# A conditioning vector of a decoder trunk requested and multiplied later

## What was changed

Vector 2's first half is requested behind unit 11's load and its second behind unit 12's (both were requested behind unit 4's), and it is multiplied behind units 11 and 12 (was 9 and 10). Vector 3 is requested behind units 16 and 17 (was 15 and 16) and multiplied behind 16 and 17 (was 15 and 16). Vector 4 is still requested behind 21 and 22, and multiplied behind 21 and 22 (was 20 and 21). Nothing else is touched.

```diff
-    AFTER = {2: 9, 3: 15, 4: 20, 5: 26, 9: 57, 10: 65, 12: 85, 13: 93, 14: 101}
+    AFTER = {2: 11, 3: 16, 4: 21, 5: 26, 9: 57, 10: 65, 12: 85, 13: 93, 14: 101}
     FIRST_HALF = {AFTER[a]: a for a in AFTER}
 
-    LOAD_BEHIND = {2: (4, 4), 3: (15, 16), 4: (21, 22), 5: (26, 27), 6: (32, 33), 7: (38, 38), 8: (46, 46),
+    LOAD_BEHIND = {2: (11, 12), 3: (16, 17), 4: (21, 22), 5: (26, 27), 6: (32, 33), 7: (38, 38), 8: (46, 46),
                    9: (50, 51), 10: (63, 64), 11: (71, 72), 12: (82, 83), 13: (91, 92), 14: (99, 100), 15: (107, 108),
                    16: (116, 116), 17: (124, 124)}
```

## The program it belongs to

```python
D_MODEL, DEPTH, N_MOD, D_FF = 1024, 2, 9, 2688
def layer(x, c, ...):
    mod = (silu(c) @ w_ada + b_ada).reshape(B, N_MOD, D_MODEL)      # nine conditioning vectors
    s1, sc1, g1, s2, sc2, g2, s3, sc3, g3 = [mod[:, k] for k in range(N_MOD)]
    h = x * (1 + sc1) + s1
    gate, up = split(h @ ffn1_wgu)
    x = layer_norm(ALPHA * x + 0.5 * (1 + g1) * ((silu(gate) * up) @ ffn1_wdown))
    h = x * (1 + sc2) + s2
    ...            # mixer: h @ w_in, pooling and a linear recurrence, @ w_out
    x = layer_norm(ALPHA * x + (1 + g2) * mix)
    h = x * (1 + sc3) + s3
    ...            # second feed-forward block, as the first, with g3
    return x
```

## The kernel as it stood

| | before |
|---|---|
| time, median of 3 runs | 1011.27 us (1010.67 to 1011.83) |
| profiled execution, span | 1008.6 us |
| TensorE (PE) busy | 985.5 us, 98% |
| VectorE (DVE) busy | 611.9 us, 61% |
| ScalarE (ACT) busy | 450.6 us, 45% |
| GpSimd (POOL) busy | 103.9 us, 10% |
| DMA | 235.67 MB, mean 234 GB/s |
| mean granted TensorE clock | 0.995 |

### Its profile

One profiled execution on the slowest core, in us unless ns is written; L12 is line 12 of the kernel. 1 busy time (PEld: TensorE's weight loads), 2 busy tenths in 40 slices (PEclk: granted clock), 3 DMA queues, 4 the chain that ended last, 5 costly groups with the idle time before them and its releaser, 6 DMA issues. The chain is left out here.

```text
span 1008.6 us, 19823 instructions
## 1 busy us (share of the span) xinstructions
PE 985.5 (98%) x8624; PEld 936.9 (93%) x8624; DVE 611.9 (61%) x929; ACT 450.6 (45%) x546; POOL 103.9 (10%) x160
## 2 busy tenths in 40 slices
PE   6989999999999999999999999999999999999996
PEld 5889999998988999999989999999998899999996
DVE  2546455557897765454567645455689866555464
ACT  2334343334685545342345434333468554444341
POOL 1140000000310430000005000000030034000000
PEclk9999999999999999999999999999999999999998
DMA  9998878876649897867677797859554867765731
GB/s 329 349 298 227 291 218 295 318 257 232 226 141 321 239 300 208 283 209 284 208 199 251 212 323 194 302 168 323 190 199 148 297 180 202 193 191 164 225 111 44
DMA packets 261361, 235.67 MB, mean 234 GB/s; under 512 B 7647, under 2 KB 239193, under 8 KB 261258
## 3 DMA queue, kind: packets, MB, share of 16 engines
q1 hardware_dynamic: 258896, 230.71, 72.3%
q0 software_dynamic: 2080, 3.58, 1.2%
q10 hardware_dynamic: 298, 0.10, 0.0%
HBM read 233.11 MB, written 1.78 MB: 233 GB/s over the span
## 5 line engine op out<-in xcount | busy, mean ns | idle before, releaser
L524 PE MATMUL bank<-m_hi,w_hi 128*128 128x264 f32 x1664 | 476.5, 286 | 6.6 <-DVE w_lo L1090 5.9
L525 PE MATMUL bank<-m_lo,w_hi 128*128 128x264 f32 x1664 | 472.6, 284 | 0.0
L526 PE MATMUL bank<-m_hi,w_lo 128*128 128x264 f32 x1664 | 472.1, 284 | 0.0
L1090 DVE TENSOR_TENSOR w_lo<-raw,w_hi 128x2048 fp32r<-128x2048 f32 (+3 forms) x154 | 333.9, 2169 | 214.3 <-ACT w_hi L863 213.7
L863 ACT ACTIVATE w_hi<-raw 128x2048 fp32r<-128x2048 f32 (+2 forms) x152 | 272.3, 1793 | 181.5 <-PE bank L526 160.7
L524 PEld LDWEIGHTS bank<-m_hi,w_hi 128*128 128x128 f32 x1664 | 314.1, 189 | 15.5 <-issue 8.4
L525 PEld LDWEIGHTS bank<-m_lo,w_hi 128*128 128x128 f32 x1664 | 314.3, 189 | 0.1
L526 PEld LDWEIGHTS bank<-m_hi,w_lo 128*128 128x128 f32 x1664 | 313.0, 188 | 0.0
L524 PE MATMUL bank<-h_hi,w_hi 128*128 128x264 f32 x672 | 193.2, 288 | 0.0
L526 PE MATMUL bank<-h_hi,w_lo 128*128 128x264 f32 x672 | 190.9, 284 | 0.0
L525 PE MATMUL bank<-h_lo,w_hi 128*128 128x264 f32 x672 | 190.8, 284 | 0.0
(11 more groups left out here) (230 smaller groups left out, 529.6 us busy)
## 6 DMA issues: line engine op xcount, KB each, us to landing
raw<-in_ffn_wgu_dram SPq DMA_DIRECT2D x168, 512.0 KB, 5.3
ada_raw<-in_w_ada_dram SPq DMA_DIRECT2D x72, 1024.0 KB, 9.3
raw<-in_ffn_wdown_dram SPq DMA_DIRECT2D x48, 512.0 KB, 3.6
raw<-in_ffn_wdown_dram SPq DMA_DIRECT2D x48, 384.0 KB, 4.3
raw<-in_w_in_dram SPq DMA_DIRECT2D x24, 512.0 KB, 4.6
raw<-in_w_out_dram SPq DMA_DIRECT2D x16, 384.0 KB, 6.3
raw<-in_w_out_dram SPq DMA_DIRECT2D x8, 256.0 KB, 6.8
x_rows<-in_x_prompt_dram SPq DMA_DIRECT2D x1, 1024.0 KB
```

Source lines behind the costliest of these rows:

```text
L524: pe.matmul(out, hi, r_hi, start=start, stop=False)
L525: pe.matmul(out, hi, r_lo, start=False, stop=False)
L526: mm = pe.matmul(out, lo, r_hi, start=False, stop=stop)
L1090: dve.tensor_tensor(w_lo[:, g % SLOTS, 0:n], raw[:, g % SLOTS, 0:n], w_hi[:, g % SLOTS, 0:n].bitcast(F32), ALU.subtract).then_inc(lo_split, 1)
```

## Forecast, written ahead of the run

TensorE, busy for 98% of the span, was taken to bound the kernel. From 1011.27 us, 4.41 us of wait and 1.5 us of slow clock were subtracted, giving 1005.3 us, 8 in 10 between 1003.8 and 1007.3.

## Measured

Change in run time: -0.68%.

The changed kernel took 1003.55 us (median of 5 runs, 1002.47 to 1004.40) against 1010.89 us (median of 5, 1010.13 to 1011.83). The ratio is 0.9932, with a 95% interval of 0.9921 to 0.9942: 0.7% faster. The profiled executions span 1008.6 us before and 1002.4 us after.

A forecast was written before the change was run, and what follows sets the result against it.

The forecast's parts named there:

- The wait of 4.41 us goes: At unit 5, ready at about 61.4 us, 3 us before TensorE asks at 64.4 us: TensorE's 4.41 us standstill disappears.
- The queue as the reason: Unit 5 lands late because vector 2's four 1 MB blocks are issued ahead of its load, with the DMA engines full.
- The slow clock goes: From 70 to 82 us, granted clock 0.87 against 1.00 costs 1.56 us; most of it goes, counted as 1.5 us.
- The slow clock is caused by the pause: Behind TensorE's wait for unit 5: with no pause before them, most of the 1.56 us of slow clock go.
- 4 MB are worth 14 us of landing: Taking 4 MB from in front of unit 5, at 270 to 291 GB/s, saves some 14 us, more than ScalarE's 7.36.
- What is moved costs nothing: Vector 2 loads at about 77 to 83 us, where 222 GB/s leave room; later sync queue holds of 2 to 3 us are harmless.
- The strongest way to a slower kernel: Vector 2 and units 11 to 13 crowd, a weight unit stalls TensorE: about 1013.5 us; slower by over 0.2%: 0.02.

## Review

### Why the prediction was right, and what was mis-sized

**The main cause.** The gain comes of requesting vector 2 later, and of nothing else. Unit 5 is a 1 MB piece of weights, which ScalarE and then VectorE must split before TensorE can multiply it. With vector 2's four blocks (4.2 MB) ahead of it on SyncE's queue, it landed at 64.5 us, and TensorE stood still for 4.41 us waiting for its split and then ran at half clock for some microseconds. With the blocks behind it, the unit landed at 52.2 us, and both losses were gone. With the request alone moved (behind units 9 and 10), and every product where it had been, the kernel took 1003.24 us, ratio 0.9925 (0.9910 to 0.9940). With the request put back and the products of vectors 2 to 4 left late, it took 1010.64 us, ratio 1.0000. The changed kernel itself took 1003.55 us against 1010.89 us.

**The wait of 4.41 us goes: right.** The forecast was that unit 5 would be split at 57.2 us, as soon as ScalarE is free, and be ready 3 us ahead of TensorE. ScalarE began it at 57.28 us, and TensorE had no wait there. That the slack is about 3 us also shows in other runs: with four blocks ahead ScalarE waited 7.36 us and TensorE 4.41, with three blocks 6.42 and 3.48, with two 1.39 and nothing.

**The queue as the reason: right.** Its halves issued at 45.7 and 46.1 us, the unit took up to 18.4 us to land behind the vector and 5.9 us without it in front. The Trainium skill, "DMA: Bandwidth & Descriptors", section "Queues, rings and completion order", says that on each DMA engine the descriptors of one ring are consumed in the order of the ring; by that rule a request's descriptors are taken up only behind those issued ahead of it on the same queue, and these 18.4 and 5.9 us agree.

**The slow clock goes: right, but under-sized.** The sum gave it 1.5 us, from a granted clock of 0.87 over the 12 us from 70 us on in one profile. That window missed the microsecond before, in which the clock had already fallen to 0.81. In that execution the slow clock cost 1.8 us: from unit 0's gate activation to unit 14's (the part of the kernel before 133 us) it took 86.53 us against 80.31 us after, 6.22 us more, of which 4.41 are the wait. In another kernel, with the vector requested ahead of unit 5 again and the products left late, the stretch was 8.11 us longer than after, of which 5.37 are the wait and 2.7 the slow clock. So both terms vary, and the sum 4.41 + 1.5 = 5.9 us rested on one execution in which both were small; the medians put the loss at 7.3 us, between 6.22 and 8.11. Outside that stretch the eight profiled executions took 920.2 to 922.1 us whatever the kernel, which is how one whose span (1008.6 us) was near the usual could hold a loss below the usual. How the usual loss divides between wait and clock stays open: the mean granted clock of the runs (0.9942 over 20 of the kernel before, 0.9966 over the 5 of the changed one) does not tell, since it also counts time in which TensorE stands idle: from 1000 to 1007 us of the kernel before TensorE was busy for 0.13 us and the granted clock was 0.60.

The median came out at 1003.55 us, 1.75 us under the 1005.3 us forecast and just under the range's low end of 1003.8. Of this, 1.4 us are the loss taken too small, and 0.4 us are the start of the sum, 1011.27 us over 3 runs, where 5 gave 1010.89. The ratio times 1011.27 us is 1004.4 us, inside the range.

**The slow clock is caused by the pause: shown.** With the pause filled by 16 products that nobody reads, and unit 5 just as late, the kernel took 1008.64 us, ratio 0.9984 (0.9974 to 0.9993), and the clock stayed at 1.00 from 69 to 74 us in the profiled execution. From unit 0's gate activation to unit 14's that kernel lost 4.56 us, all of it to late weights. Two of its 10 runs, at 1010.13 and 1010.95 us, lay within the range of the kernel before (1009.50 to 1012.09), so the filling may fail now and then; no trace of them shows it. The Trainium skill, "TensorE: Matmul & The Clock Gate", section "What's actually happening", says that the array's default state is throttled and that activity releases it, with two states, 1.2 and 2.4 GHz; the half clock (0.50) of 70 to 73 us in the kernel before, and its absence when the pause is filled, agree.

**4 MB are worth 14 us of landing: a little high.** From issue to landing unit 5 took 18.4 - 5.9 = 12.5 us less. The estimate took 270 to 291 GB/s, the rate at which weight units pass; while the vector passed, the DMA engines moved 404 GB/s. It made no difference to the forecast, since 7.4 us were enough. A price of 3.6 us for each block did mislead where the margin was thin: with three blocks ahead I expected 0.8 us of wait and measured 3.48 (1007.76 us), as the fourth block was worth only 0.9 us.

**What is moved costs nothing: right.** The strongest way to a slower kernel had been that vector 2 and units 11 to 13 crowd each other and make a new wait. None came, nor did the moved vectors 3 and 4 make one: TensorE's waits for weights fell from 5.9 us in 3 to 1.5 us in 2. SyncE did stand for up to 2.9 us (146.9 to 149.8 us) before a block of vector 4, as forecast, and the next unit's load came only at 153.9 us, when its slot was free. Even with all four blocks requested at once behind unit 11, unit 12 landed 14.3 us after its issue and TensorE did not wait (1002.83 us, ratio 0.9923). There the unit is issued 14.1 us before ScalarE is free for it, and lands in 14.3 us; unit 5 had 11.1 us (46.1 to 57.2 us) and took up to 18.4 us.

**Open.** Why the price of a block ahead of unit 5 is uneven (0.9 us from four to three, 5.0 from three to two, 3.3 each from two to none) is not told by the rate. With three blocks the halves of unit 5 landed some 4 us apart, beside unit 6's transfers and others from GpSimd (0.42 of the 1.97 MB that passed from 55 to 62 us in the kernel before); which of them held the second half wasn't tried.

### What to carry to other kernels

A large request that nobody needs yet should not stand on the queue ahead of a small one with little lead: look for the one engine wait that ends in a transfer, count the megabytes issued ahead of that transfer, and move them to where the lead is longer. Size and lead decide together: two 1 MB blocks at the tight place and four at a slacker one were free alike. And a pause of TensorE, where it is the bound, can cost more than its length (4.41 us of wait came with 1.8 us of slow clock); size both parts from several executions, since one profile can show their low side.

### What the runs showed that I had not expected

- The cost of the same kind of pause varies. After a wait of 4.41 us the clock fell at about 69.6 us, behind the wait's end, and cost 1.8 us; in the other kernel it fell at about 67.6 us, inside a wait of 5.37 us, and stayed down until about 74.5 us, which cost 2.7 us. A pause of 3.48 us cost 1.8 us as well, where I had thought that a shorter pause would cost nothing through the clock.
- Idle TensorE time can be worth filling: 16 useless products in the wait, with the weights as late as before, made the kernel 1.9 us faster.
- The rate of the same 16 DMA engines went with what they moved. It was 404 GB/s (47 to 53 us) while vector blocks passed, which the code reads in rows of 1024 floats, and 281 GB/s (55 to 62 us) while gate and up units passed, in rows of 128 floats, the DMA share being over 1 in both. GpSimd's transfers, beside both, are not the reason: with hardly any of them the rate was 404 GB/s behind the later burst (80 to 90 us) and 284 GB/s while units passed (62 to 66 us in the kernel before). That the row length is the reason was not tried by itself.
